# A hybrid decoder layer on 8 cores: the order of the first projections and of the last half's norms, and eleven products of constants

## The chip, the cores and the metric

The kernel runs on all 8 cores of one Trainium2 chip. Each core handles one element of the batch, and the cores exchange nothing. A core has five engines that run side by side and meet at semaphores: TensorE (PE, the matrix products; PEld is its weight load), VectorE (DVE), ScalarE (ACT), GpSimd (POOL) and SyncE (SP). SP and POOL issue the DMA transfers here. The metric is the device time of the slowest core in microseconds, as the median of several runs.

## The reference, cut to what matters

One layer, per batch element: x of 2048 tokens by 1024, 256 memory tokens. Four stages follow one another.

```python
h = rms_norm(x, norm_mix)
q_a, k_a, v_a, q_r, f_r, i_r, g_r = split(h @ w_in)
q_a, k_a = partial_rotary(q_a, pos), partial_rotary(k_a, pos)
att = rms_norm(sliding_window_sink_attention(q_a, k_a, v_a, sinks), att_out_gain)  # window 128
rec = hgrn2_chunkwise(q_r, f_r, i_r, lower_bounds)        # gated recurrence, 4 heads of 128, chunks of 64
rec = rms_norm_head(rec) * hg_out_gain * silu(g_r)
x = x + concat(att, rec) @ w_out
x = x + cross_attention(rms_norm(x) @ w_xq, rms_norm(mem) @ w_xkv) @ w_xo          # 4 heads, 256 keys
x = x + (silu(gate) * up) @ w_down                        # FFN, hidden 2816, in thirds
y = rms_norm(x, norm_final)
```

## The kernel before

**Tiling.** Everything is held transposed, features on the partitions. The 2048 tokens form four groups of 512 (`G`). A normed chunk of x, `H`, is 128 features by 512 tokens; a projection unit is 8 products of 128 by 512, one per chunk of features, into one bank of PSUM (`PS`), and its weights are one tile of 128 by 1024 in a slot of `W`. The mixing stage (attention and recurrence) runs in eight halves of 256 tokens, `half(0)` to `half(7)`; each takes two heads of the recurrence and two attention blocks, and finishes the two heads of the half before. Then come the cross attention, over 16 items of a group and a head (`x_scores`, `x_den`, `x_fill`), and the FFN.

**Order.** Nothing is scheduled by a planner: each engine has a program of its own (`pe_program`, `act_program`, `dve_program`, `pool_program`, `sp_program`), whose order is written out by hand, and waits for semaphores in that order. An engine that waits holds up all that stands behind it.

**Banks.** Projections take banks 0, 1 and 2 in turn (`dense`); a product into a bank waits until the reader of the bank's last content has given it back. Bank 3 is for the sums of norms: a sum is a product of squares with a matrix of ones (L425, L742 for attention, L689 for the recurrence), and ScalarE turns it into the root with a logarithm and an exponential (`root`, L963 and L966). Banks 4 to 7 serve attention and recurrence.

**The opening.** SP issues the parameters, the eight chunks of x of group 0 and the positions. ScalarE squares each chunk (L973), TensorE sums them (L425), ScalarE makes the root, and VectorE the eight chunks of `H` (L1334). Ahead of them VectorE does four of the eight steps of the rotary angles (`tables`, L1378 to L1400), after them the other four; ScalarE's two sines (`sin_tables`) come next in its order, and then the copies of the projections in the order of

```python
QKV = ["k", "v", "qr", "q0", "q1", "q2", "q3"]
```

`k` is the keys, `v` the values (token-major, L470), `qr` the rotary features of all query heads, `q0` to `q3` the queries. `swap` is a product with a permutation that the rotary needs (L499); `rope` is VectorE's part (L1408 to L1416). SP then moves the rotated rows into `KA` and `QA` (`rope_rows`), which the first attention scores (L705) wait for. The load of all weights from `wu` (L1794, POOL) starts when chunk 5 of x has landed. Units of `W` 16 to 21 are a ring in the order of `_ring`.

**The last half.** In `half(7)` the cross attention's weights are folded with the keys (`xa`, L562, copied to `W` by ScalarE at L1140 and by VectorE at L1352), along with `wout` of group 2 (L511, added to x by VectorE at L1430). `hg` is a projection of the recurrence (L457), `hg_T`, `hg_U`, `hg_A`, `hg_O` and `hg_SS` its products (L633, L646, L656, L669 with L678, L689); VectorE masks (`hg_am`, L1436), steps the state eight times (`hg_rec`, L1457), gates (`hg_og`, L1468) and scales (`hg_out`, L1479); POOL scales each state (`hg_states`, L1803). Attention is exponential (`swa_exp`, L1088), mask (L1508), product with V and denominators (L723, L731), `swa_den` (L1096, L1100), `swa_att` (L1518), square (`att_sq`), sum (`att_sum`), root (`att_root`), scale (`att_scale`, L1529). `half_norm(7, ...)` makes the chunks of `H` for the cross attention of group 0 (L1334), two at a time between the other work of the half. After half 7 stand the last heads, `x_scores(0)`, and `xb`, which folds the values with the output weights (L583, with `XVT` brought back from memory by SP, L1923). SP brings the last half of x of group 3 at L1871.

Of the kernel before, what the change touches and what calls it, by code (L numbers as in the profile page):

```python
# [241 lines left out]
QKV = ["k", "v", "qr", "q0", "q1", "q2", "q3"]  # L242


def slots(hi):
# [36 lines left out]
def _ring():  # L282
    lst = [(x, 0) for x in QKV[0:6]]
    for hi in range(NHALF):
        lst += ring_units(hi)
    return lst + [("wout", 2, m) for m in range(4, 8)] + [("xo", u) for u in range(6)] + [("wout", 3, m) for m in range(8)]
# [35 lines left out]
class Plan:  # L322
# [45 lines left out]
    def dense(self, key):  # L368

        self.bank[key] = self.turn  # L370
        self.turn = (self.turn + 1) % 3
        return self.bank[key]
# [34 lines left out]
def pe_program(nc, M, P):  # L407
    pe, T, PS = nc.tensor, P.T, P.ps
    ONES, IDENT, PSW = M.ONES, M.IDENT, M.PSW
# [19 lines left out]

    def sums(tag, g, nq):  # L430
        for c in range(8):
            one_sum(tag, g, c, nq)

# [404 lines left out]

    pe.wait_ge(*T["in_cst"].at(0))
    sums("n1", 0, 4)  # L840
    for x in QKV:
        qkv(x, 0)
        if x == "v":
            swap("k", 0)
        if x == "q0":
            swap("qr", 0)
# [12 lines left out]
    hg_A(15)  # L859
    hg("g", 15)  # L860
    x_scores(0)
    hg_U(15)
    hg_O(14)
    xb(0)
    hg_O(15)
    xb(1)
    att_sum(7)
    hg_SS(14)
# [88 lines left out]
def act_program(nc, M, P):  # L957
# [151 lines left out]
    def att_root(hp):  # L1109
        root(("att", hp), 3, P.ra, M.RA, 256, 1.0 / 512)  # L1110
# [61 lines left out]
    def half(hi):  # L1172
# [37 lines left out]
        swa_exp(n0, 0)  # L1210
        slot(hi, 3)
        hg_exp(a)
        swa_exp(n0, 1)
        slot(hi, 4)
        hg_exp(b)
        swa_exp(n1, 0)
        slot(hi, 5)
        swa_den(n0)
        if hi > 0:
            att_root(hi - 1)  # L1220
# [19 lines left out]
    norm_root("n1", 0)  # L1240
    sin_tables(0)
    for x in QKV:
        if x == "v":
            va_copy(0)
        else:
            qc_copy(x, 0)
# [7 lines left out]
    att_sq(7)  # L1254
    hg_silu("g", 15)
    x_exp(0)
    hg_o2(14)
    xb_copy(0)
    hg_o2(15)
    xb_copy(1)  # L1260
    att_root(7)
    xb_copy(2)
# [62 lines left out]
def dve_program(nc, M, P):  # L1325
# [224 lines left out]
    def half(hi):  # L1550
# [30 lines left out]
        slot(hi, 4)  # L1581
        if hi != 1:
            half_norm(hi, ALL[0:2])
# [3 lines left out]
        hg_gate(b)  # L1587
        if hi != 1:
            half_norm(hi, ALL[2:4])
        swa_att(n0)  # L1590
        swa_mask(n1, 1)
        slot(hi, 6)
        if hi != 1:
            half_norm(hi, ALL[4:6])
# [3 lines left out]
        if hi > 0:  # L1598
            hg_out(c)
        if hi != 1:  # L1600
            half_norm(hi, ALL[6:8])
# [28 lines left out]
    for hi in range(NHALF):  # L1630
        half(hi)

    wout(2, 4)
    wout(2, 5)
# [4 lines left out]
    hg_am(15)  # L1639
    for k in range(4):  # L1640
        hg_rec(15, 2 * k, 2 * k + 2)
        att_scale(6, k)
    hg_og(14)
    xb_copy(0)
    hg_og(15)
    xb_copy(1)
    for hh in range(4):
        att_scale(7, hh)
    xb_copy(2)
# [136 lines left out]
def pool_program(nc, M, P):  # L1786
# [51 lines left out]
    pool.dma_start(out=M.CB[:, :, :].rearrange("p a b -> p (a b)"), in_=M.cst[:, :]).then_inc(*T["in_cst"].tick(0))  # L1838
    pool.wait_ge(*T["in_x05"].at(0))
    for x in QKV:  # L1840
        load((x, 0))
# [9 lines left out]
    pool.wait_ge(*P.qa.take("xw", 3))  # L1851
    for u in (6, 7):
        load(("xo", u))
    hg_states(14)
    for u in range(2, 6):
        load(("xo", u))
# [10 lines left out]
def sp_program(nc, M, P):  # L1867
# [49 lines left out]
    for s in (4, 5):  # L1917
        sp.wait_ge(*P.w[s].take("xk", held(s)))
    sp.dma_start(out=M.W[:, 4:6, :], in_=M.kvs[:, 0:2048].rearrange("p (a b) -> p a b", a=2)).then_inc(*T["in_xk"].tick(0))
    sp.wait_ge(*T["pe_att"].at(("av", 15)))  # L1920
    x_load("3", 3, 3, 1)
    sp.wait_ge(*P.att[0].take("xv", 2))
    sp.dma_start(out=M.XVT[:, :, :].rearrange("p a b -> p (a b)"), in_=M.kvs[:, 2048:4096]).then_inc(*T["in_xv"].tick(0))  # L1923
    for p, (g, t0, nt) in enumerate(FIN):
# [153 lines left out]
```

## Time and profile before

| | us |
|---|---|
| median of 3 runs | 978.28 (977.96 to 978.54) |
| the profiled execution's own time | 977.35 |
| its span, slowest core (core 5) | 976.3 |
| spans of the eight cores | 973.7 to 976.3 |
| TensorE busy | 925.9 (95%) |
| VectorE, ScalarE, GpSimd busy | 500.6, 423.0, 153.4 |

The span runs from the first to the last instruction of one core. Busy times are of the slowest core. A product has a tail, so the durations of products that follow each other overlap: what one occupies is the distance of starts. The granted clock of TensorE is a share of 2.4 GHz; 0.50 is 1.2 GHz.

### The profile page before, as it was taken

Reading aid. Unit: us, or ns where it says so; the run is one execution under the profiler, and the core shown is the slowest. Engines: PE = TensorE matmul, PEld = TensorE weight load, DVE = VectorE, ACT = ScalarE, POOL = GpSimd, SP = SyncE. Lnnn points to the kernel's source line nnn. Section 1 sums busy time; section 2 is a strip of 40 time slices with the busy share of each in tenths; the row PEclk is TensorE's granted clock in tenths of the full one; section 3 lists DMA queues with packets and bytes.
Section 4 is the critical chain, followed back from the end, with each engine's and each line's share of the span. In section 5 each row is a group of like instructions: output and inputs, shape, how many; then the busy total and the mean of one; then the engine's idle time right before and its main releaser. Section 6 shows DMA issues by size and latency. Waiting matters only on the chain.

```text
span 976.3 us, 17099 instructions; the slowest of 8 cores (973.7 to 976.3 us)
## 1 busy us (share of the span) xinstructions
PE 925.9 (95%) x5205; PEld 450.3 (46%) x5205; DVE 500.6 (51%) x909; ACT 423.0 (43%) x739; POOL 153.4 (16%) x311
## 2 busy tenths in 40 slices
PE   4888999999999789999999999999999999999996
PEld 1444475456456344444444444444444444444444
DVE  4268678597585766677683222332111342112377
ACT  3488877977878646555542111000111001111343
POOL 5113343223223241100020000100000000000000
PEclk9989999999999999999999999999999999999999
DMA  9994398653561774300237212221223221000036
GB/s 179 171 231 104 63 133 251 100 88 99 115 88 38 148 120 76 54 1 1 44 54 119 40 28 42 41 38 29 34 44 44 41 38 20 2 0 1 1 117 228
DMA packets 41557, 74.87 MB, mean 77 GB/s; under 512 B 3968, under 2 KB 9856, under 8 KB 41344
## 3 DMA queue, kind: packets, MB, share of 16 engines
q0 software_dynamic: 25488, 45.82, 31.3%
q1 hardware_dynamic: 15984, 27.96, 8.7%
q8 instruction: 48, 0.79, 0.3%
q14 instruction: 37, 0.30, 0.1%
HBM read 109.48 MB, written 9.44 MB: 122 GB/s over the span
## 4 chain that ended last, share of the span: by engine, by line
PE 86%; DVE 5%; issue 3%; ACT 2%; DMA 2%; SPq 0%; DVEq 0%; ACTq 0%; POOL 0%; POOLq 0%
PE PS L933 31%; PE PS L511 16%; PE PS L457 12%; PE PS L815 6%; PE PS L601 5%; PE PS L903 4%; PE PS L470 3%; PE PS L705 1%; PE PS L544 1%; DVE X L1773 1%; PE PS L723 1%; DMA T<-pos 1%; DVE H L1334 1%; PE PS L731 1%; PE PS L425 1%
## 5 line engine op out<-in xcount | busy, mean ns | idle before, releaser
L933 PE MATMUL PS<-HTF,W 128*128 128x512 bf16 x1408 | 304.9, 379 | 0.7 <-DVE HTF L1334 0.7
L933 PEld LDWEIGHTS PS<-HTF,W 128*128 128x128 bf16 x1408 | 137.7, 98 | 167.2 <-issue 1.4
L1299 ACT ACTIVATE GS<-PS 128x512 f32<-128x512 f32 x88 | 52.5, 597 | 345.2 <-PE PS L933 345.2
L1794 POOL DMA_DIRECT2D W<-wu x174 | 92.9, 550 | 556.8 <-PE PS L933 186.6
L1744 DVE TENSOR_TENSOR HID<-PS,GS 128x512 bf16<-128x512 f32 x88 | 60.9, 692 | 230.3 <-PE PS L933 229.2
L457 PE MATMUL PS<-H,W 128*128 128x512 bf16 x576 | 141.5, 389 | 10.1 <-DVE H L1334 5.9
L511 PE MATMUL PS<-HID,W 128*128 128x512 bf16 x480 | 103.9, 379 | 0.0
L1421 DVE TENSOR_TENSOR X<-PS,X 128x512 f32<-128x512 f32 x96 | 66.0, 691 | 72.2 <-PE PS L511 59.2
L457 PEld LDWEIGHTS PS<-H,W 128*128 128x128 bf16 x576 | 54.2, 99 | 76.2 <-issue 23.5
L511 PEld LDWEIGHTS PS<-HID,W 128*128 128x128 bf16 x480 | 47.0, 98 | 56.6
L1803 POOL TENSOR_SCALAR SGB<-ST,LG 128x128 bf16<-128x128 f32 x112 | 46.3, 414 | 102.3 <-DVE ST L1457 91.6
L601 PE MATMUL PS<-XO,W 128*128 128x512 bf16 x256 | 59.8, 379 | 0.6 <-DVE XO L1670 0.6
L815 PE MATMUL PS<-H,W 128*128 128x512 bf16 x256 | 58.2, 379 | 1.2 <-DVE H L1334 1.2
L903 PE MATMUL PS<-HID,W 128*128 128x512 bf16 (+1 forms) x280 | 50.3, 336 | 0.7 <-DVE X L1764 0.6
L1334 DVE SCALAR_TENSOR_TENSOR H<-X,PRM,NR 128x512 bf16<-128x512 f32 x64 | 44.6, 746 | 2.6 <-ACT NR L966 2.3
L470 PE MATMUL PS<-W,H 128*128 128x128 bf16 x640 | 41.9, 229 | 0.2 <-DVE X L1430 0.2
L470 PEld LDWEIGHTS PS<-W,H 128*128 128x128 bf16 x640 | 40.0, 104 | 3.2 <-issue 2.1
L815 PEld LDWEIGHTS PS<-H,W 128*128 128x128 bf16 x256 | 25.0, 98 | 31.9 <-issue 2.3
L601 PEld LDWEIGHTS PS<-XO,W 128*128 128x128 bf16 x256 | 24.9, 98 | 30.0 <-issue 2.1
L903 PEld LDWEIGHTS PS<-HID,W 128*128 128x128 bf16 x280 | 27.0, 98 | 23.0 <-issue 1.3
L1457 DVE SCALAR_TENSOR_TENSOR ST<-ST,LG,PS 128x128 f32<-128x128 f32 x96 | 33.1, 345 | 8.1 <-POOL SGB L1803 3.1
L1311 ACT ACTIVATE FQ<-X 128x512 bf16<-128x512 f32 (+1 forms) x40 | 21.2, 542 | 33.4 <-DVE X L1764 27.1
(144 smaller groups left out, 1044.9 us busy)
## 6 DMA issues: line engine op xcount, KB each, us to landing
W<-wu POOLq DMA_DIRECT2D x158, 256.0 KB, 5.2
X<-xT SPq DMA_DIRECT2D x12, 1024.0 KB, 10.9
yT<-X SPq DMA_DIRECT2D x6, 1024.0 KB, 4.3
W<-wu POOLq DMA_DIRECT2D x16, 224.0 KB, 3.3
X<-xT SPq DMA_DIRECT2D x8, 256.0 KB, 7.3
yT<-X SPq DMA_DIRECT2D x8, 256.0 KB, 2.2
T<-pos SPq DMA_DIRECT2D x4, 256.0 KB, 7.1
MEMX<-memT SPq DMA_DIRECT2D x1, 1024.0 KB, 31.4
```

The costliest lines, as they stand in the source:

```text
L457: mm = pe.matmul(M.PS[pb][:, :], lhsT=w[:, c * 128:(c + 1) * 128], rhs=h[:, c, :], start=c == 0, stop=c == 7)
L470: mm = pe.matmul(M.PS[pb][:, tt * 128:(tt + 1) * 128], lhsT=h[:, c, tt * 128:(tt + 1) * 128], rhs=w[:, c * 128:(c + 1) * 128], start=c == ...
L511: mm = pe.matmul(M.PS[pb][:, :], lhsT=w[:, c * 128:(c + 1) * 128], rhs=src(c), start=c == 0, stop=c == nk - 1)
L601: mm = pe.matmul(M.PS[pb][:, :], lhsT=M.W[:, BSLOT[c], m * 128:(m + 1) * 128], rhs=M.XO[g % 2][:, c, :], start=c == 0, stop=c == 7)
L815: mm = pe.matmul(M.PS[pb][:, :], lhsT=M.W[:, ASLOT[c], a0:a0 + 128], rhs=M.H1[g % 2][:, c, :], start=c == 0, stop=c == 7)
L903: mm = pe.matmul(M.PS[pb][:, 0:n], lhsT=w[:, c * 128:(c + 1) * 128], rhs=M.HID[:, c, g * G + t0:g * G + t0 + n], start=c == 0, stop=c == l ...
L933: mm = pe.matmul(M.PS[pb][:, :], lhsT=w[:, c * 128:(c + 1) * 128], rhs=M.HTF[g][:, c, :], start=c == 0, stop=c == 7)
L1299: act.activation(out=M.GS[pair % 2][:, :], in_=M.PS[pa][:, :], func=AF.Silu).then_inc(*T["act_gate"].tick())
L1334: dve.scalar_tensor_tensor(out=dst[:, c, 0:ncol], in0=src[:, c, 0:ncol], scalar=M.PRM[:, col:col + 1], in1=M.NR[:, 0:ncol], op0=ALU.mult, ...
L1421: dve.tensor_tensor(out=M.X[g][:, m, :], in0=M.PS[pb][:, :], in1=M.X[g][:, m, :], op=ALU.add).then_inc(*T["dve_x"].tick(key))
L1744: dve.tensor_tensor(out=M.HID[:, jj, g * G:(g + 1) * G], in0=M.PS[pa + 1][:, :], in1=M.GS[pair % 2][:, :], op=ALU.mult).then_inc(*T["dve_m ...
L1794: pool.dma_start(out=dst, in_=M.wu[unit_of(key), :, 0:n]).then_inc(*T["w%d" % s].tick())
```

## The change

It has three parts.

1. *The opening.* The order of the first group's projections becomes `k`, `qr`, `v`, `q0` to `q3` (`QKV0`), with a fixed bank for each and for the two swaps, outside the turn of banks 0 to 2. ScalarE copies `k` and `qr` before its sines. TensorE issues eleven products of a constant matrix with constants (`warm`) between the sums of the norm, two after the first, two after the second and seven after the last; nothing reads their result. The weight loads wait for chunk 3 of x instead of 5.
2. *The last half and what follows it.* In half 7, ScalarE does the exponentials of the recurrence and the second pair of scores ahead of the copy of `v` 15, and the attention root ahead of the denominators. VectorE's eight norm chunks leave half 7 and stand right behind it, followed by the four `att_scale` of half 6. `att_sum(7)` and `hg_U(15)` go ahead of `x_scores(0)`, `att_root(7)` ahead of `x_exp(0)`, `att_scale(7)` ahead of `hg_og(14)`.
3. *Two transfers.* SP brings `XVT` ahead of the last half of x of group 3, and POOL issues the weights `xo` 2 and 3 ahead of the states of head 14.

```diff
+QKV0 = ["k", "qr", "v", "q0", "q1", "q2", "q3"]
+BANK0 = {"k": 0, "qr": 1, "v": 2, "q0": 7, "q1": 4, "q2": 2, "q3": 3}
+SWAP0 = {"k": 5, "qr": 6}
@@ _ring
-    lst = [(x, 0) for x in QKV[0:6]]
+    lst = [(x, 0) for x in QKV0[0:6]]
@@ Plan.dense
+        if key[0] in QKV and key[1] == 0:
+            self.bank[key] = BANK0[key[0]]
+            return self.bank[key]
+        if key[0] == "swap" and key[2] == 0:
+            self.bank[key] = SWAP0[key[1]]
+            return self.bank[key]
@@ pe_program
+    def warm(n):
+
+        for _ in range(n):
+            pe.matmul(M.PS[7][:, :], lhsT=ONES, rhs=M.CB[:, 2:6, :].rearrange("p a b -> p (a b)"), start=True, stop=True)
...
-    sums("n1", 0, 4)
-    for x in QKV:
+    for c in range(8):
+        one_sum("n1", 0, c, 4)
+        warm({0: 2, 1: 2, 7: 7}.get(c, 0))
+    for x in QKV0:
         qkv(x, 0)
+        if x == "qr":
+            swap("k", 0)
         if x == "v":
-            swap("k", 0)
-        if x == "q0":
             swap("qr", 0)
...
     hg("g", 15)
+    att_sum(7)
+    hg_U(15)
     x_scores(0)
-    hg_U(15)
     hg_O(14)
     xb(0)
     hg_O(15)
     xb(1)
-    att_sum(7)
@@ act_program, half
-        slot(hi, 3)
-        hg_exp(a)
-        swa_exp(n0, 1)
+        if hi < 7:
+            slot(hi, 3)
+            hg_exp(a)
+            swa_exp(n0, 1)
+        else:
+            hg_exp(a)
+            swa_exp(n0, 1)
+            slot(hi, 3)
         slot(hi, 4)
         hg_exp(b)
         swa_exp(n1, 0)
+        if hi == 7:
+            att_root(hi - 1)
         slot(hi, 5)
         swa_den(n0)
-        if hi > 0:
+        if 0 < hi < 7:
             att_root(hi - 1)
@@ act_program
     norm_root("n1", 0)
-    sin_tables(0)
-    for x in QKV:
+    for x in QKV0:
         if x == "v":
+            sin_tables(0)
             va_copy(0)
...
     hg_silu("g", 15)
+    att_root(7)
     x_exp(0)
...
-    att_root(7)
     xb_copy(2)
@@ dve_program, half: four times
-        if hi != 1:
+        if hi not in (1, 7):
             half_norm(hi, ALL[0:2])
@@ dve_program, after the halves
+    half_norm(7, ALL)
+    for hh in range(4):
+        att_scale(6, hh)
     wout(2, 4)
     wout(2, 5)
...
     hg_am(15)
-    for k in range(4):
-        hg_rec(15, 2 * k, 2 * k + 2)
-        att_scale(6, k)
+    hg_rec(15, 0, 8)
+    for hh in range(4):
+        att_scale(7, hh)
     hg_og(14)
     xb_copy(0)
     hg_og(15)
     xb_copy(1)
-    for hh in range(4):
-        att_scale(7, hh)
@@ pool_program
-    pool.wait_ge(*T["in_x05"].at(0))
-    for x in QKV:
+    pool.wait_ge(*T["in_x03"].at(0))
+    for x in QKV0:
         load((x, 0))
...
-    for u in (6, 7):
+    for u in (6, 7, 2, 3):
         load(("xo", u))
     hg_states(14)
-    for u in range(2, 6):
+    for u in (4, 5):
         load(("xo", u))
@@ sp_program
+    sp.wait_ge(*P.att[0].take("xv", 2))
+    sp.dma_start(out=M.XVT[:, :, :].rearrange("p a b -> p (a b)"), in_=M.kvs[:, 2048:4096]).then_inc(*T["in_xv"].tick(0))
     sp.wait_ge(*T["pe_att"].at(("av", 15)))
     x_load("3", 3, 3, 1)
-    sp.wait_ge(*P.att[0].take("xv", 2))
-    sp.dma_start(out=M.XVT[:, :, :].rearrange("p a b -> p (a b)"), in_=M.kvs[:, 2048:4096]).then_inc(*T["in_xv"].tick(0))
```

## Rows read from the trace of the kernel before

**Rows 1.** The cores: span and mean granted clock.

```profile
core 1: 975.4 us, clock 0.990
...
core 5: 976.3 us, clock 0.987
```

**Rows 2.** Core 5 by stretch: length, engines' busy time, clock, DMA share, GB/s.

```profile
0.00:50.00 50.00, 32.85 (x155) 14.58 (x156) 15.35 (x33) 21.40 (x34) 16.39 (x34) 0.97 1.00 175
...
600.00:700.00 100.00, 100.00 (x465) 45.30 (x463) 31.14 (x45) 7.76 (x13) 7.40 (x15) 1.00 0.26 39
...
310.00:372.00 62.00, 52.52 (x332) 0.94 0.71 122
```

**Rows 3.** TensorE's timeline in the opening: start, us, line, tiles, count, idle before.

```profile
18.43 5.11 PE L457 MATMUL PS<-H,W 128*128 128x512 bf16 x8 [3.67 <-DVE H L1334]
23.34 3.60 PE L470 MATMUL PS<-W,H 128*128 128x128 bf16 x32
28.99 0.38 PE L499 MATMUL PS<-KA,CB 128*128 128x512 bf16 x1 [2.05 <-ACT KA L1013]
...
35.00 12.25 PE L457 MATMUL PS<-H,W 128*128 128x512 bf16 x56
47.85 0.50 PE L705 MATMUL PS<-QA,KA 64*128 64x512 bf16 x2 [0.61 <-DMA QA<-QC]
48.28 1.96 PE L470 MATMUL PS<-W,H 128*128 128x128 bf16 x32
```

**Rows 4.** Granted clock: stretch, length, TensorE busy, clock, DMA share, GB/s.

```profile
80.30:84.80 4.50, 2.26 (x6) 1.00 0.02 7
84.80:88.20 3.40, 3.26 (x20) 0.50 0.14 12
...
361.30:364.70 3.40, 3.40 (x15) 0.50 0.71 122
```

**Rows 5.** The chain in the opening: start, us, what.

```profile
6.16 8.76 DMA T<-pos
...
41.09 6.52 DMA QA<-QC
```

**Rows 6.** ScalarE's timeline in the opening.

```profile
25.70 1.28 ACT L1022 ACT_TABLE_LOAD   x1 [9.46 <-DVE COS L1400]
```

**Rows 7.** VectorE's timeline in the opening.

```profile
17.43 5.39 DVE L1334 SCALAR_TENSOR_TENSOR H<-X,PRM,NR 128x512 bf16<-128x512 f32 x8 [0.30 <-issue]
```

**Rows 8.** TensorE's waits, 310 to 372 us: sum, times, longest; core 5, last row core 4.

```profile
PE PS L669 <- DVE EB L1462: 2.0, 1, 2.0
PE PS L457 <- DVE X L1430: 1.9, 1, 1.9
PE PS L689 <- ACT RA L963: 1.8, 2, 1.1
PE PS L562 <- DVE W L1352: 1.3, 2, 0.9
PE PS L705 <- ACT E L1088: 1.1, 1, 1.1
PE PS L583 <- DVE W L1352: 0.7, 2, 0.4
...
PE PS L583 <- DMA XVT<-kvs: 2.0, 1, 2.0
```

**Rows 9.** VectorE's timeline after the last half.

```profile
345.83 0.34 DVE L1457 SCALAR_TENSOR_TENSOR ST<-SC,EB,PS 128x128 f32<-128x128 f32 x1
...
349.52 0.15 DVE L1462 COPY EB<-LG 128x1 f32<-128x1 f32 x1
...
360.02 1.28 DVE L1352 CAST W<-PS 128x512 bf16<-128x512 f32 x2
```

**Rows 10.** Landing of x halves: two issued at 42 us, one at 331.

```profile
DMA to landing us min/median/max: 17.1/22.5/27.8
...
DMA to landing us min/median/max: 8.8/8.8/8.8
```

More of the change, by code:

```diff
@@ L428, in one_sum @@
             PS[3].fill((tag, g), T["pe_sum"])
-    def sums(tag, g, nq):
-        for c in range(8):
-            one_sum(tag, g, c, nq)
+    def warm(n):
+        for _ in range(n):
+            pe.matmul(M.PS[7][:, :], lhsT=ONES, rhs=M.CB[:, 2:6, :].rearrange("p a b -> p (a b)"), start=True, stop=True)
     def half_sums(hi, cs):
@@ L1587, in half @@
         hg_gate(b)
-        if hi != 1:
+        if hi not in (1, 7):
             half_norm(hi, ALL[2:4])
@@ L1592, in half @@
         slot(hi, 6)
-        if hi != 1:
+        if hi not in (1, 7):
             half_norm(hi, ALL[4:6])
@@ L1599, in half @@
             hg_out(c)
-        if hi != 1:
+        if hi not in (1, 7):
             half_norm(hi, ALL[6:8])
```

## The prediction

> **What bounds the kernel now.** I read the views in this order: the spans of the cores, the busy time by stretch, TensorE's timeline and the chain in the opening, its waits around the last half, and VectorE's timeline there.
>
> The spans lie close together, from 973.7 to 976.3 us; the slowest core, core 5, has the lowest mean granted clock and core 1 is at 975.4 [rows 1]. From 500 us on TensorE has hardly a gap and from 600 none (the stretch from 600 to 700 stands for three like it), so nothing that moves there costs or gives anything, and what is won earlier is kept: the end comes earlier by just that [rows 2]. There are two holes in TensorE's time. The first 50 us hold 32.85 us of work, and 310 to 372 us holds 52.52 of 62, so 9.5 us idle [rows 2]. The change edits just these two places.
>
> In the opening, the reader is to see the following [rows 3 to 7]. The products of `k` (L457) are paced by VectorE [rows 3], which delivers a chunk of H each 0.66 us (8 in 5.39) [rows 7]. `v` (L470) takes 3.60 us for 32 products; such a unit takes 1.96 at 48 us. Then TensorE idles 2.05 us until ScalarE has copied `k`, because the copy stands behind the sine tables (table load at 25.70 [rows 6]), and those behind VectorE's angle steps. After that pause the granted clock is 0.50, the 1.2 GHz level, from 30.2 to 33.6 us; core 5 has three more such stretches of 3.4 us, from 84.8, 337.4 and 361.3, of which two stand in the rows, and one of 6.8 us from 54.1 [rows 4]. From 35.00 seven units run densely (12.25 us, 1.73 each), and the first scores come at 47.85.
>
> **The opening, part by part.** The granted clock reads 1.00 before 27 us, but `v` at 113 ns per 128 columns, against 61 at 48 us, is the 1.2 GHz level; durations decide here.
>
> *Weights from chunk 3 on.* The weight loads wait for x chunk 3 instead of 5. The chunks come some 0.65 us apart, so the loads start about 1.3 us earlier. Positions land at 14.92 [rows 5], VectorE turns them in four steps until 17.1, and H starts at 17.43 [rows 7], although the norm's root is ready at 16.23. So positions, not x, set the start of H, and now weight packets run beside them. Cost between 0 and 1.3 us (all of the head start taken from them); I take 0.6, half. Beside it: the Trainium skill (DMA: Bandwidth & Descriptors, Queues, rings and completion order) says each engine takes turns packet by packet between the queues that it has work for. By that the half would be right; it speaks against this part of the change.
>
> *Eleven products of constants.* At the 1.2 GHz level a 512-column product occupies 0.43 us (0.58 with its tail). Two behind the first sum (7.15) and two behind the second (9.08) end before the next chunk is squared, or delay a sum by at most 0.5 us while three chunks are still to come; seven behind the last sum take 3.0 us, from 14.6 to 17.6, inside the wait for H (14.76 to 18.43). Cost: nothing; without that cover 4.7 us. Gain: `k` stays paced by VectorE at either level, so only its last product and what follows can win. A row with the same pattern is the `k` of the second group: at full clock, a product each 0.66 us from 80.3 to 84.8, 2.26 us busy in 4.5, and then 0.50 granted from 84.8 to 88.2 [rows 4]. I take it that this happens again: `qr`, behind the paced `k`, runs at 1.2 GHz for some 2.7 to 3.4 us, whatever the constants did. Their gain is bounded by 0 and 1.7 (3.4 us at half rate); I take 0. The Trainium skill (TensorE: Matmul & The Clock Gate, What's actually happening) puts it that the throttled state is the default and activity lifts it. By it alone the constants would leave the opening at full rate, the 1.7 us of the first rival.
>
> *New order `k`, `qr`, `v`, with the tables behind the copies.* With H 0.6 us later: `k` ends at 24.1; `qr` at 27.2 (6 products at 0.43, 2 at 0.22); swap `k` 27.4; `v` to 29.3; swap `qr` 29.5; `q0` 31.3; seven units more to 43.4. Before, they ended at 47.25. Banks: `q2` needs `v`'s bank at 33.0; ScalarE copies `qr` at 27.8, loads the table (1.28), does both sines until 30.3 and copies `v` by 30.9. The first `f` needs `k`'s bank at 36.5; the rope frees it at 31.1. So no wait for a bank. Gain: 47.25 less 43.4, 3.8. The rope's rows: the last is issued 4 us earlier and takes the 6.52 us of now [rows 5], landing at 43.6; ScalarE reaches its first exponential only 2.5 us after the scores (its table load at 48.01 and two logarithms stand ahead), so that landing hides. I book 4.0 with 0.2 for bank waits gone; bounds 2 and 5.8.
>
> *Does it survive?* DMA is full (share 1.0) until some 77 us. The second half of group 1's x takes 27.8 us from issue at 42.85 [rows 10], landing at 70.64, and ScalarE squares it at 70.80; but behind these squares ScalarE then waits for gate products, a good 1 us of slack. Its issue stands behind the rope's rows and moves 4 us too. I book no loss.
>
> **Around the last half, part by part.** TensorE's waits there sum to 9.4 us [rows 8].
>
> - Exponentials ahead of the copy of `v` 15: ScalarE no longer waits for that copy's product (1.53 us idle). Removes 1.1 (L705).
> - The root of the attention norm ahead of the denominators frees bank 3: removes 1.1 of the 1.8 at L689. The sum and root of half 7 put ahead of x_scores remove the other 0.7, and the logarithm's table load (1.28) with them, which exp shares.
> - Norm chunks taken out of half 7: eight at 0.70, 5.6 us of VectorE. The copies of `xa` come earlier: removes 1.3 (L562) and 1.1 of the 1.9 at L457.
> - They stand behind half 7 instead, with four att_scale (1.7), so 7.1 us ahead of the add of wout(2,4). I follow VectorE: half 7 now ends at 338.26; in the new order the second denominators come 3.1 us earlier (the waits of 1.1, 1.1 and 0.9 ahead of them gone) and the 1.4 us of norm chunks behind them go, so about 333.7. Then 7.1 + two adds 1.3 + mask 0.6 + eight steps 3.85 (now 345.83 to 349.67 [rows 9]) + adds 1.2 + mask 0.6 + eight steps 3.85 + att_scale 1.7 + gate 0.7 + first copy 0.6 end at 355.2. Now that copy ends at 360.7 [rows 9], 5.5 later. VectorE is thus the bound of this stretch; it has no gap left, where it now idles 4.6 and 3.2 us.
> - TensorE's new waits: wout(2,7) for the bank of wout(2,4), 0.7; hg_U(15) and x_scores for VectorE's steps, 0.6; xb(1) for that first copy, and small ones behind it, 1.9. Gone are also the 2.0 at L669 and 0.7 at L583, and the 1.6 to 2.0 that cores 0 and 4 wait for XVT in their place [rows 8], since x_scores now lies ahead.
>
> Sum: removed 1.1 + 1.8 + 1.3 + 1.1 + 2.0 + 0.7 = 8.0, new 3.2: 4.8, and with 0.2 of small waits 5.0. Bounds: 2, if the denominators come no earlier, and 8, if no new wait comes.
>
> *Transfers.* XVT is no longer behind x's last half, and still goes only once wout(2,7) is done; it lands in 5.1 us now, against some 8 us of work before xb. The last half of x waits for it: issued near 343.7 instead of 330.99, needed by the first add of wout(3), near 367. It takes 8.8 us now [rows 10]; 23 are free. The two weights moved ahead of the states on GpSimd need wout(2,4) and (2,5), done by 338, before the first state near 343. Nothing for either.
>
> *Clock.* Cores 5 and 6 have 0.50 granted at 337.4 to 340.8 and at 361.3 to 364.7, each behind one of the waits that go [rows 4, 8]; cores 3 and 7 one such stretch, cores 0, 1, 2 and 4 none. Each costs 1.7. Core 5 would come to 976.3 - 9.0 - 3.4 = 963.9, core 1 to 975.4 - 9.0 = 966.4; the slowest of eight decides: 966.4. The profiled execution's own time is 1.05 above its span, and the median of the three runs 0.93 above that time: 968.4.
>
> **The rivals.** (a) *The constants hold the full clock through `qr` and `v`*: 1.7 less, 966.7. For it: 3 us of dense work right ahead of `k`. Against: [rows 4]. (b) *The opening's gain is lost in DMA*: positions 1.3 later and x's second half late, 1 us of gain left: 971.4. For it: full queues until 77 us; against: the slack named. (c) *VectorE holds the last half*: with half 7's end hardly earlier, 7.1 us of norm and scaling lie ahead of wout(2,4)'s bank; gain 1 instead of 5: 972.4. For it: no gap left. Against: its 5.6 us came out of the half. The last x transfer at the 27.8 us of the opening would cost 4.5 and give about the same, 972.9. (d) *A lower granted clock*: with holes closed in one place, new short ones (xb(1), wout(2,7)) are each followed by 1.2 GHz stretches, 1.7 us apiece; from seven more on the slowest core on the result is slower, 980.3. For it: two waits of 2 us did this on core 5. Against: cores 0, 1, 2 and 4 had the same waits and no such stretch. (e) *Nothing*: both places off the path; about 978. Against: 500 to 900 us without a gap.
>
> **How the numbers follow.** Forecast 0.55, (a) 0.13, (b) 0.12, (c) 0.11, (d) 0.05, (e) 0.04. A measurement tells 0.2% (2 us) from no change. Faster: all but (d) and (e), 0.91; same 0.04; slower 0.05. The range reaches from 964 (a with an opening of 5.8 and more at the end) to 973 (b, c).
>
> **What would show it.** Right: no wait of L499 for ScalarE near 29 us; first scores near 43.5; H starting near 18.0; VectorE without a gap from 333 to 355; x_scores(1) near 362 on core 5 (now 370.4). Wrong: scores after 45.5; squares of group 1 waiting for x; TensorE waiting over 2 us at wout(2,7), or over 3 at xb(1).

## The result and the profile after

The change takes the kernel from 978.28 us (median of the three runs shown above) to 968.39 us (median of four, 967.70 to 969.09), a ratio of 0.9899 with a 95% interval of 0.9881 to 0.9916. Now and then a run is some per cent longer, mostly with the cores of one die at a lower granted clock; such runs, a fourth one of the kernel before with 1051.48 us among them, are left out of the medians and ratios here and below. The profiled execution took 968.7 us; its cores span 964.6 to 967.7 us where they spanned 973.7 to 976.3.

The cores of the kernel after, which answer to [rows 1]:

```profile
core 1: 966.6 us, clock 0.989
...
core 5: 967.7 us, clock 0.990
```

Core 1 is 8.8 us shorter and core 5 is 8.6. Core 5 by stretch, columns as in [rows 2]:

```profile
0.00:50.00 50.00, 34.20 (x174) 14.73 (x174) 19.38 (x40) 26.21 (x43) 16.71 (x34) 0.97 0.97 179
305.00:367.00 62.00, 54.91 (x372) 28.27 (x369) 45.45 (x87) 40.86 (x74) 19.06 (x40) 0.97 0.80 128
350.80:354.20 3.40, 3.25 (x8) 1.20 (x9) 1.38 (x3) 1.03 (x2) 0.00 (x0) 0.50 1.04 201
```

The hole around the last half is shorter: 62 us now hold 54.91 us of TensorE's work, 2.4 more than the same length did in [rows 2]. The third row is the one stretch of 1.2 GHz that core 5 has left there; it had two.

TensorE's timeline of the opening on core 5, which answers to [rows 3]:

```profile
15.27 2.18 PE L443 MATMUL PS<-CB 128*128 128x512 bf16 x7
18.83 0.86 PE L468 MATMUL PS<-H,W 128*128 128x512 bf16 x3 [1.38 <-DVE H L1354]
...
21.97 0.38 PE L468 MATMUL PS<-H,W 128*128 128x512 bf16 x1 [0.29 <-DVE H L1354]
22.63 3.59 PE L468 MATMUL PS<-H,W 128*128 128x512 bf16 x9 [0.29 <-DVE H L1354]
26.01 0.63 PE L510 MATMUL PS<-KA,CB 128*128 128x512 bf16 x1
26.44 2.00 PE L481 MATMUL PS<-W,H 128*128 128x128 bf16 x32
...
28.49 13.98 PE L468 MATMUL PS<-H,W 128*128 128x512 bf16 x64
42.66 0.50 PE L716 MATMUL PS<-QA,KA 64*128 64x512 bf16 x2 [0.20 <-DMA QA<-QC]
```

L443 are the seven constants behind the last sum, L468 the units of 512 columns, L510 the swaps, L481 `v`, L716 the first scores. The wait of 2.05 us ahead of the first swap is gone, `qr` follows `k` without a gap (nine products of L468 in one row: the last of `k` and the eight of `qr`), and `v` takes 2.00 us where it took 3.60. The table load now stands behind the copy of `qr`, as ScalarE's timeline shows:

```profile
26.91 1.28 ACT L1035 ACT_TABLE_LOAD   x1
```

TensorE's waits around the last half, which answer to [rows 8]: of core 5 (sum, times, longest), and the first of core 0.

```profile
PE PS L594 <- DMA XVT<-kvs: 2.2, 1, 2.2
PE PS L573 <- DMA W<-wu: 0.9, 1, 0.9
PE PS L522 <- DVE X L1450: 0.8, 1, 0.8
PE PS L657 <- DVE EB L1482: 0.7, 1, 0.7
...
PE PS L826 <- DVE X L1450: 0.4, 1, 0.4
...
PE PS L594 <- DMA W<-wu: 1.5, 1, 1.5
```

Every wait for VectorE or ScalarE of 1.1 us or more in [rows 8] is gone. The wait of xb for XVT is not: it stood on six of the eight cores before (1.3 to 2.0 us) and stands on four after (0.7 to 2.2), core 5 now among them. Beside it, xb (L594) waits for a weight of `xo` on four cores, which it did on none before, and L573 in the half itself on some.

The medians over the eight cores of the two profiled executions tell where the time came from. The columns are starts in us, the last the end.

| | H | first scores | first product of xa | second x_scores | end |
|---|---|---|---|---|---|
| before | 17.4 | 47.5 | 309.0 | 369.0 | 975.1 |
| after | 18.0 | 43.5 | 305.2 | 359.5 | 965.5 |
| difference | 0.6 | -4.0 | -3.8 | -9.5 | -9.6 |

From the first product of xa to that of the cross attention's denominators (`x_den`) it was 63.6 us on the four cores without a stretch of 1.2 GHz near 337 or 360. After, it is 59.1 to 60.5 us (median 59.9) on the seven without one, and 61.6 on core 5.

### The profile page after: what moved, and what is told of

It is laid out like the page before. It is cut to its first block, busy times and chain, and to the rows that moved or that the text cites. A ratio compares the mean times of both kernels' runs of the same rounds, so it can differ in the third digit from the quotient of the medians.

```text
span 967.7 us, 17121 instructions; the slowest of 8 cores (964.6 to 967.7 us)
## 1 busy us (share of the span) xinstructions
PE 921.7 (95%) x5216; PEld 448.7 (46%) x5216; DVE 501.0 (52%) x909; ACT 422.6 (44%) x739; POOL 153.3 (16%) x311
## 4 chain that ended last, share of the span: by engine, by line
PE 83%; DMA 6%; DVE 5%; issue 3%; ACT 2%; SPq 1%; DVEq 0%; POOL 0%; ACTq 0%; POOLq 0%
PE PS L946 31%; PE PS L522 15%; PE PS L468 10%; PE PS L826 5%; PE PS L612 5%; PE PS L916 4%; PE PS L481 3%; DMA X<-xT 3%; DVE H L1354 2%; DMA W<-wu 1%; PE PS L716 1%; DMA XVT<-kvs 1%; DVE X L1794 1%; PE PS L555 1%; PE PS L734 1%
## 5 line engine op out<-in xcount | busy, mean ns | idle before, releaser
L468 PE MATMUL PS<-H,W 128*128 128x512 bf16 x576 | 137.5, 382 | 6.6 <-DVE H L1354 5.4
L1441 DVE TENSOR_TENSOR X<-PS,X 128x512 f32<-128x512 f32 x96 | 66.0, 690 | 72.2 <-PE PS L522 59.2
L468 PEld LDWEIGHTS PS<-H,W 128*128 128x128 bf16 x576 | 53.6, 98 | 69.0 <-issue 15.3
L826 PE MATMUL PS<-H,W 128*128 128x512 bf16 x256 | 58.2, 379 | 1.6 <-DVE H L1354 1.2
L481 PE MATMUL PS<-W,H 128*128 128x128 bf16 x640 | 40.3, 225 | 0.2 <-DVE X L1450 0.2
L481 PEld LDWEIGHTS PS<-W,H 128*128 128x128 bf16 x640 | 38.6, 101 | 3.6 <-issue 2.6
```

The lines of the kernel that those rows point to most:

```text
L468: mm = pe.matmul(M.PS[pb][:, :], lhsT=w[:, c * 128:(c + 1) * 128], rhs=h[:, c, :], start=c == 0, stop=c == 7)
L481: mm = pe.matmul(M.PS[pb][:, tt * 128:(tt + 1) * 128], lhsT=h[:, c, tt * 128:(tt + 1) * 128], rhs=w[:, c * 128:(c + 1) * 128], start=c == ...
L826: mm = pe.matmul(M.PS[pb][:, :], lhsT=M.W[:, ASLOT[c], a0:a0 + 128], rhs=M.H1[g % 2][:, c, :], start=c == 0, stop=c == 7)
L1441: dve.tensor_tensor(out=M.X[g][:, m, :], in0=M.PS[pb][:, :], in1=M.X[g][:, m, :], op=ALU.add).then_inc(*T["dve_x"].tick(key))
```

## The experiments

Twelve kernels were run in three groups, each beside the kernel before on the same chip (978.97, 979.54 and 979.06 us). Ratios are to that kernel, with the 95% interval; they are estimated from all the runs and can differ from the ratio of the two medians by up to 0.7 thousandths. The kernel after was not in these groups, so what is said against it goes by the ratios. Views and medians over the cores are of one execution of each kernel; the times are of three to seven. "H to scores" is the median over the cores from the start of H to the first scores: 29.9 us before, 25.5 after. "xa to denominators" is the stretch at the end of the last section. It has a median of 64.2 us before and 60.0 after, and of 59.2 to 60.2 in the five kernels below that keep the last half of the kernel after.

### The two places by themselves

**Opening alone.** QKV0, its banks, the constants and the loads from chunk 3 stay; around the last half all is as before.

```
-    att_sum(7)
-    hg_U(15)
     x_scores(0)
+    hg_U(15)
...
+    att_sum(7)
```

> The opening's part of the change alone. Theory (the prediction's sum): the first scores come 4.0 us earlier than in the kernel before, at 43.5 as the median of cores, nothing is lost until the last half, and the time falls by 4.0 (ratio 0.996). Rival (gain lost in DMA): scores earlier by 4, but the first transpose of the second half or the last half earlier by under 2, ratio over 0.998. The stretch from the first xa to the first x_den keeps its 63.6 us or more.

Measured: 975.22 us, 0.9961 (0.9946 to 0.9976). H starts at 17.8, the first scores at 42.9, xa at 305.7, 3.3 us earlier than before. Seven of its cores have a stretch of 1.2 GHz that begins between 332 and 336 us, where two had one near 337 before; its xa to denominators has a median of 65.3 us, 1.1 more than before.

**Last half alone.** The opening is that of before, weights from chunk 5 included.

```
...
-    for c in range(8):
-        one_sum("n1", 0, c, 4)
-        warm({0: 2, 1: 2, 7: 7}.get(c, 0))
-    for x in QKV0:
+    sums("n1", 0, 4)
+    for x in QKV:
         qkv(x, 0)
...
```

> The last half's part and the moved transfers alone. Theory: xa to x_den shrinks as in the changed kernel, from 63.6 (65.2 as the median with the slow stretches) to about 59.7, and the time falls by 4 to 5.5 (ratio 0.9945 to 0.996); together with the opening alone the two sum to the whole 1.0%. Rival: the two parts need each other, and the sum of the two alone misses the whole by over 2 us.

Measured: 974.42 us, 0.9953 (0.9938 to 0.9968). xa to denominators has a median of 60.1 us (58.6 to 62.1). The slowest core waits longest for XVT (here xb is L584):

```profile
PE PS L584 <- DMA XVT<-kvs: 2.7, 1, 2.7
```

The two parts add up: the product of the ratios is 0.9914, the whole 0.9899 and within the intervals. The opening gives 3.9 thousandths and the last half 4.7, some 4 and 5 us: about half each, as predicted.

### The opening taken apart

**No constants.**

```
     for c in range(8):
         one_sum("n1", 0, c, 4)
-        warm({0: 2, 1: 2, 7: 7}.get(c, 0))
```

> The changed kernel without the eleven products. Theory (the paced k costs the full clock whatever the constants did): scores at 43.5 as with them, within 0.7 us, the time within 0.1%. Rival (constants hold or bring the full clock): qr and v run at 113 ns per 128 columns, no or later full clock, scores 1.7 us or more later, ratio to before 0.9917 or above.

Measured: 969.98 us, 0.9907 (0.9894 to 0.9921); scores at 43.8, H to scores 25.4 us against 25.5 with them.

**Loads from chunk 5 again.**

```
-    pool.wait_ge(*T["in_x03"].at(0))
+    pool.wait_ge(*T["in_x05"].at(0))
```

> The changed kernel with the weight loads waiting for chunk 5 of x again. Theory: positions land 0.6 us earlier, H starts at 17.4 instead of 18.0 (median of cores), scores up to 0.6 earlier; k is not held by its weights by more than 0.5. Rival: the early start matters, k waits for its weights, and the scores come 0.5 or more later.

Measured: 968.52 us, 0.9891 (0.9875 to 0.9907). H starts at 16.9 and the scores come at 42.4, each 1.1 us earlier. But the time does not move. H to scores is 24.7 us; what the clock has to do with that follows below.

**Order alone.** Both edits together: no constants, loads from chunk 5. What is left of the opening is the order, the banks and the tables behind the copies.

> The changed kernel with neither the eleven products nor the earlier start of the weights: of the opening only the order, banks and tables are left. Theory (the order is the whole gain of the opening, the other two cancel or cost): H at 17.1 as the median, scores at 42.5 to 43.2, ratio within 0.1% of the changed kernel or below it. Rival: constants and early weights carry part of the gain, ratio 0.992 or more.

Measured: 969.72 us, 0.9906 (0.9893 to 0.9919); H at 17.8, H to scores 25.6 us, xa at 305.0. The order by itself thus has the whole gain of the opening within what the runs can tell. The 1.1 us of H that the run before showed are not there again, with the same wait for chunk 5. Over all profiled executions the positions land at a median of 14.4 to 15.4 us with chunk 5 (five kernels) and 15.0 to 15.8 with chunk 3 (nine), and the first weight lands between 17.6 and 18.6 either way. The earlier issue therefore brings nothing that shows; whether it costs some 0.4 us of H stays open.

**One constant behind each of the first seven products of `k`.** TensorE idles there while VectorE makes the next chunk.

```
+            if key == ("k", 0) and c < 7:
+                warm(1)
```

> The changed kernel with one more constant product behind each of the first seven products of k, so that TensorE is not left idle for half of each step of H. Theory (what costs the clock is that k is paced by VectorE with TensorE idle between): the granted clock stays 1.00 on cores where the constants had brought it up, qr and v run at 1.95 us and less, and the scores come 1 to 2 us earlier than 43.5. Rival (the clock falls for another reason, or the fillers hold k up): scores at 43.5 or later.

Measured: 968.30 us, 0.9886 (0.9872 to 0.9900); scores at 42.6 with H at 18.3, so H to scores is 24.5, 1.0 us less than after. This run and the next rows show what the clock does behind `k`. First core 4 of the kernel after by windows: ahead of `k`, in it, and behind it.

```profile
14.00:18.80 4.80, 4.15 (x9) 1.12 (x9) 2.67 (x6) 2.27 (x4) 4.80 (x10) 1.00 1.05 176
18.90:22.20 3.30, 1.97 (x6) 0.55 (x6) 3.30 (x6) 0.00 (x0) 3.30 (x7) 1.00 1.12 170
22.30:25.60 3.30, 3.02 (x8) 0.99 (x8) 2.99 (x7) 0.59 (x1) 0.71 (x2) 0.50 1.08 165
```

TensorE's timeline of the same core, constants and the first product of `k`:

```profile
15.56 3.19 PE L443 MATMUL PS<-CB 128*128 128x512 bf16 x7
18.91 0.38 PE L468 MATMUL PS<-H,W 128*128 128x512 bf16 x1 [0.15 <-issue]
```

Then core 6 of this run, in `k` with the gaps filled and behind it:

```profile
18.50:24.00 5.50, 4.11 (x14) 0.93 (x15) 5.50 (x9) 0.00 (x0) 4.05 (x8) 1.00 1.08 173
24.00:30.00 6.00, 5.95 (x51) 3.74 (x53) 2.81 (x6) 4.17 (x6) 0.00 (x0) 1.00 1.10 169
```

Ahead of `k` the granted 1.00 is not the speed: seven constants in 3.19 us are 0.43 us each, which is the 1.2 GHz level. But the first product of `k` takes 0.38 us by itself, the full clock (0.58 is the lower one), so on this core the constants have brought the clock up just in time. `k` is then busy for 1.97 of 3.30 us, and what follows is granted 0.50. With the gaps filled (4.11 of 5.50 busy) it stays at 1.00. TensorE's timeline of that core shows the same in durations:

```profile
24.00 2.12 PE L468 MATMUL PS<-H,W 128*128 128x512 bf16 x9
```

That is the last product of `k` and all eight of `qr` at about 0.22 us each; after, the like row on core 5 took 3.59. One core does not make the rule, though. From the last product of `k` to the last of `qr` it takes 1.74 us where all of `qr` is at full clock, and 3.37 us where none is. In the kernel after it is 2.82 to 3.37 us on all eight cores; with the gaps filled it is 1.73 to 1.74 on all eight. Counted in the same way over the profiled executions with the new order of the opening:

| | cores with all of `qr` at full clock |
|---|---|
| kernel after | 0 of 8 |
| seven other kernels with constants, gaps not filled | 15 of 56 |
| no constants (two kernels) | 1 of 16 |
| gaps filled (two kernels) | 16 of 16 |

Five of the 15 are in the run with chunk 5, hence its 24.7 us from H to scores. And filled gaps bring the clock back more than they keep it: only on cores 6 and 7 of this run is all of `k` at full clock, on the other six a part of its products takes 0.58 us or more before the rest takes 0.38.

The ratio leans the same way as these rows, but its interval overlaps that of the kernel after by most of its length.

### Around the last half

**ScalarE's part undone.** The exponentials stand behind the copy of `v` 15 again, and the root of the attention norm behind the denominators.

```
-        if hi < 7:
-            slot(hi, 3)
-            hg_exp(a)
-            swa_exp(n0, 1)
-        else:
-            hg_exp(a)
-            swa_exp(n0, 1)
-            slot(hi, 3)
+        slot(hi, 3)
+        hg_exp(a)
+        swa_exp(n0, 1)
...
-        if hi == 7:
-            att_root(hi - 1)
...
-        if 0 < hi < 7:
+        if hi > 0:
```

> The changed kernel with ScalarE's order in the last half as before (copy of v 15 ahead of the exponentials, attention root behind the denominators). Theory (each swap removes 1.1 us of wait): the waits of 1.1 at the scores (exponential) and 1.1 at the recurrence's sum (root) come back, the half ends 2.2 us later, and VectorE, which bounds what follows, too; xa to x_den 2 us longer than 59.9. Rival: hidden behind VectorE's chain or the transfers, under 0.7 us.

Measured: 971.53 us, 0.9930 (0.9917 to 0.9942), so 3.1 thousandths of the time (3 us) more than after. On every core these two waits are back:

```profile
PE PS L700 <- ACT RA L976: 1.1, 1, 1.1
PE PS L716 <- ACT E L1101: 1.1, 1, 1.1
```

They are the two terms of 1.1 us of the prediction, and xa to denominators is 62.0 us instead of 60.0.

**Norm chunks in half 7 again.** The first of the two edits stands at four places.

```
-        if hi not in (1, 7):
+        if hi != 1:
             half_norm(hi, ALL[0:2])
...
-    half_norm(7, ALL)
```

> The changed kernel with VectorE's eight norm chunks back inside the last half. Theory (VectorE is the bound behind the half in either place): the waits at wout(2,7) and at the recurrence's state product vanish (0.8 and 0.7), but 1.3 for VectorE's copies of xa and 1 at the last gate projection come back; xa to x_den 60 to 62 against 59.9. Rival (moving the norms is the gain): xa to x_den 63 or more. Second rival (it cost): under 59.4.

Measured: 973.42 us, 0.9943 (0.9927 to 0.9959), 4.4 thousandths more than after. The waits of core 1, the slowest of it, and a window of that core:

```profile
PE PS L594 <- DMA W<-wu: 2.5, 1, 2.5
PE PS L468 <- DVE X L1450: 1.9, 1, 1.9
PE PS L573 <- DVE W L1372: 1.9, 2, 1.6
```

```profile
334.60:338.00 3.40, 3.26 (x8) 1.17 (x9) 2.77 (x6) 0.00 (x0) 1.40 (x3) 0.51 0.96 115
```

The 1.9 at L468 and 1.6 to 1.9 at L573 are back on all eight cores; they are the 1.9 and 1.3 of [rows 8]. Five of the cores also have a stretch at 1.2 GHz that begins between 332 and 336 us, and three one that begins between 324 and 329; no core of the kernel after has one there. Each is worth 1.7 us by the rule of the prediction (half of 3.4). In xa to denominators the median rises by only 1.1 us (61.1), since VectorE is then ahead behind the half and other waits shrink; the slowest core has 64.9. So this edit is worth about 4 us of time, of which waits and clock stretches are seen and no single wait has the sum. Part of the lateness of this execution lies elsewhere: its median core reaches xa at 306.8, 1.6 us later than after, and the norm chunks stand behind that.

**x ahead of XVT again.** SyncE's order of before, with all else as after.

```
-    sp.wait_ge(*P.att[0].take("xv", 2))
-    sp.dma_start(out=M.XVT[:, :, :].rearrange("p a b -> p (a b)"), in_=M.kvs[:, 2048:4096]).then_inc(*T["in_xv"].tick(0))
     sp.wait_ge(*T["pe_att"].at(("av", 15)))
     x_load("3", 3, 3, 1)
+    sp.wait_ge(*P.att[0].take("xv", 2))
+    sp.dma_start(out=M.XVT[:, :, :].rearrange("p a b -> p (a b)"), in_=M.kvs[:, 2048:4096]).then_inc(*T["in_xv"].tick(0))
```

> The changed kernel with SyncE's two transfers in the old order (the last half of x at the product of attention block 15, then the values). Theory (XVT is slowed by company: the x half right behind it and the weights): with x issued near 325 it has landed before XVT starts, XVT lands in 6 us or less instead of 7.9, and the first xb waits 1 to 2 us less on the cores where it waited; in return the weights of the last half land later, and waits for them grow by about 1. Net within 1 us of the changed kernel. Rival (the move was worth it): xa to x_den longer than 59.9 by 1 us or more.

Measured: 973.26 us, 0.9936 (0.9922 to 0.9949). x's half is issued at 325.1 and has landed at 338.6 (medians), before XVT starts on every core, and still XVT took 9.7 us (median). My theory that x's half beside it slows it, which asked for at most 6, is wrong. Its landing on the slowest core, and the wait that follows from it there:

```profile
DMA to landing us min/median/max: 11.9/11.9/11.9
```

```profile
PE PS L594 <- DMA XVT<-kvs: 4.9, 1, 4.9
```

All eight cores wait for XVT, 1.4 to 4.9 us. What else moved while XVT was under way tells why. The queue of the weights (packets, MB, share of 16 engines) in the 11.9 us of this core, and in the 9.6 us of core 5 of the kernel after:

```profile
q0 software_dynamic: 839, 1.52, 82.2%
...
q0 software_dynamic: 415, 0.75, 55.8%
```

Over the cores it moved a median of 1.11 MB beside XVT here, 0.51 after, and 0.02 in the next run; XVT landed in 9.7, 7.9 and 5.8 us. The two weights issued last before XVT took 13.9 us here and 9.5 after. So x's half, on its way until 338.6, goes with weights that come late, and it is these that stand beside XVT.

**Two weights behind the states again.** GpSimd's order of before.

```
-    for u in (6, 7, 2, 3):
+    for u in (6, 7):
         load(("xo", u))
     hg_states(14)
-    for u in (4, 5):
+    for u in range(2, 6):
         load(("xo", u))
```

> The changed kernel with the weights xo 2 and 3 issued behind the states of head 14 again. Theory: two loads fewer run beside XVT, which lands in some 6.5 us instead of 7.9; but xo 2 and 3 are issued some 9 us later and land after 352, so the wait moves to xb(1); net within 0.7 us. Rival: xo 2 and 3 hold xb(1) by 2 us or more, and the time is over 0.2% longer.

Measured: 974.04 us, 0.9945 (0.9931 to 0.9959). XVT now lands in 5.8 us (median), and it is the weight that is late, 1.2 to 4.3 us at xb. On core 1:

```profile
PE PS L594 <- DMA W<-wu: 4.0, 1, 4.0
```

**x only once XVT has landed.**

```
+    sp.wait_ge(*T["in_xv"].at(0))
     sp.wait_ge(*T["pe_att"].at(("av", 15)))
     x_load("3", 3, 3, 1)
```

> The changed kernel with the last half of x issued only when XVT has landed (issue near 346 instead of 341). Theory (XVT and the weights xo 2 to 5 are held by the megabyte of x beside them): XVT lands in some 6 us, as it did when the two weights were away, and the waits of the first two xb for XVT and weights (1 to 2.2 us on six of eight cores) fall under 0.7; x lands by 359, ahead of the first add at 364; xa to x_den 59 or less as the median, and the time 1 us under that of the changed kernel. Rival (x comes too late, or it is the weights alone that crowd): x_den no earlier, or a wait of x's add.

Measured: 968.49 us, 0.9895 (0.9882 to 0.9908). XVT takes 7.9 us as before the edit, so x beside it is not what slows it; the weights' queue moved 0.75 MB in its time instead of 0.51 and took the room. What x's half does slow is the last weights of `xo`: the two issued behind XVT land in 7.7 us instead of 10.6 (medians), the waits for a weight at xb are gone, xa to denominators falls from 60.0 to 58.6, and XVT's own wait stays, 0.7 to 1.8 us on four cores. The time can't be told from that of the kernel after. Nor can the cores: over the four executions of each kernel the median core ends at 965.3 us on average, and at 965.0 in the kernel after.

**Together.** Chunk 5, the filled `k`, and x behind XVT's landing.

> Three edits on top of the change: weight loads wait for chunk 5, a constant product behind each of the first seven of k, and the last half of x after XVT has landed. Theory: 1.1 us from the positions, 0.9 from the clock, 1 from XVT: some 3 us under the changed kernel, ratio 0.986 to 0.988. Rival: the terms do not add, as the earlier opening runs into the second half of group 1's x; ratio over 0.989.

Measured: 968.36 us, 0.9893 (0.9879 to 0.9908). The parts are there in the trace: scores at 42.1, all of `qr` at full clock on all cores, xa to denominators 58.7, and a median core that ends at 963.7 us instead of 965.5. The slowest core is far behind it:

```profile
core 1: 964.2 us, clock 0.990
core 2: 963.5 us, clock 0.993
core 3: 966.8 us, clock 0.992
```

The time is that of the kernel after. The 1.8 us of the median core are mostly those of two single executions: over the four of each kernel it ends at 964.4 us on average instead of 965.0, and the slowest core 0.1 us earlier. No version that was run beats it by what can be measured.

## Why the prediction was right, and where it was not

The time, 968.39, is at the 968.4 that was forecast, with the direction and the two places right. The sum met it partly by errors that cancel. The slowest core's span was put at 966.4 and is 967.7, 1.3 more. Against it, the median was put 0.93 above the profiled execution and came 0.3 below it. Core 1 was put at 966.4 and came at 966.6, but core 5 at 963.9 and came at 967.7: that core 1 was named as the slowest hid a miss of 3.8 us on the core that is. (The sign given for core 5, the second x_scores near 362, came at 361.8, but 362 leaves out the 3.4 us of clock that the 963.9 takes off.)

**The opening** came out term by term but for one reason given. H at 18.0 and scores at 43.5 were both forecast. The wait for the copy of `k` is gone and the order alone carries the gain. The constants were booked at nothing: H to scores is 25.4 and 25.6 us without them and 25.5 with. The reason given, a paced run and then 0.50 as in the second group [rows 4], holds for this execution: the record falls to 0.50 in or right behind `k` on six of eight cores, and on cores 0 and 7 every product of `k` takes 0.58 or 0.59 us, so that the constants had not lifted the clock at all. As it was put, "whatever the constants did", it is too strong: in the other kernels with constants all of `qr` ran at full clock, as rival (a) has it, on 15 of 56 cores, and without constants on 1 of 16. The Trainium skill (TensorE: Matmul & The Clock Gate, What's actually happening) says that activity lifts the clock from a throttled default; the 16 of 16 cores with filled gaps agree. In the ratios, the pairs with and without constants differ by 0.8 and 1.5 thousandths with overlapping intervals; a gain of about 1 us is not excluded. The 0.6 of H was met in the medians and its cause (weight packets beside the positions) was not settled. Of the 4.0 at the scores 3.8 are left at xa, so x's second half was not late: rival (b) did not come.

**The last half** was mis-sized: 5.0 booked, 3.7 measured (63.6 to 59.9, over the cores without a stretch at 1.2 GHz). Core 5 went from 66.8 to 61.6, 5.2 where 8.4 was booked with its two stretches. Most of the working holds. These rows of VectorE on core 5 are the end of half 7, its norm and scaling, the first and the last of the states' steps, and the first copy:

```profile
330.58 0.68 DVE L1499 TENSOR_TENSOR REC<-SG,RO 128x512 bf16<-128x512 f32 x1
331.18 5.38 DVE L1354 SCALAR_TENSOR_TENSOR H<-X,PRM,NR 128x512 bf16<-128x512 f32 x8
336.48 1.67 DVE L1549 SCALAR_TENSOR_TENSOR ATT<-AT,PRM,RA 128x256 bf16<-128x256 f32 x4
...
339.86 0.34 DVE L1477 SCALAR_TENSOR_TENSOR ST<-SC,EB,PS 128x128 f32<-128x128 f32 x1
...
350.75 0.74 DVE L1488 SCALAR_TENSOR_TENSOR SG<-PS,PRM,SG 128x512 f32<-128x512 f32 x1
352.92 0.69 DVE L1372 CAST W<-PS 128x512 bf16<-128x512 f32 x1 [1.43 <-PE PS L594]
```

VectorE has no gap over 0.2 us from 331.2 to 351.5, as forecast: 333 to 355, which was reckoned without the 3.8 of the opening. Its first copy ends at 353.6. Two sizes were missed: measured from xa, half 7 ends for VectorE 3.7 us earlier than before (25.8 us behind xa, was 29.5) where 4.6 was worked out, and the first copy ends 1.8 us later than forecast (48.2 and 46.4 us behind xa). The wait forecast for wout(2,7), 0.7, is 0.8; those ahead of hg_U(15) and x_scores, 0.6 together, are 0.7 and 0.4. The two waits for ScalarE are worth what was booked, by the run that brings them back. Rival (c) did not come.

**The step that failed is "Transfers: Nothing for either."** Before its first copy VectorE now idles 1.43 us on core 5, because TensorE is late and not the other way: of the 1.9 us that were booked for xb waiting for VectorE 0.2 came there, and a wait for DMA took their place. On core 4, where xb waits for no transfer, 1.4 of them came. XVT was costed at the 5.1 us of core 5's trace. After:

```profile
DMA to landing us min/median/max: 9.6/9.6/9.6
```

Its median over the cores went from 7.1 to 7.9 us, so core 5 was the most favourable row to read it from. The two weights that moved ahead of the states are GpSimd's last issues before XVT's, which goes at 340.9. GpSimd's timeline, core 5:

```profile
334.33 0.53 POOL L1815 DMA_DIRECT2D W<-wu  x1 [1.26 <-PE PS L522]
336.06 0.53 POOL L1815 DMA_DIRECT2D W<-wu  x1 [1.20 <-PE PS L522]
```

With them back behind the states XVT took 5.8 us. The DMA issues of core 5 from 325 to 356 us (count, KB each, median us to landing):

```profile
W<-wu POOLq DMA_DIRECT2D x11, 256.0 KB, 8.2
X<-xT SPq DMA_DIRECT2D x1, 1024.0 KB, 15.1
...
XVT<-kvs SPq DMA_DIRECT2D x1, 512.0 KB, 9.6
```

Six of the eight cores wait at xb for XVT, a weight or both, 1.0 to 2.5 us in all, and three at L573 for a weight (0.9), where nothing was booked. The two that do not, cores 3 and 4, have 59.1 and 59.3 us from xa to the denominators, against a median of 59.9: so some 0.7 of the 1.3 us that are missing go to transfers at xb. The rest goes with waits of some 0.4 us each that the sum did not have, for ScalarE's copies at xa (L573) and at xb (L594). The Trainium skill (DMA: Bandwidth & Descriptors, Queues, rings and completion order) says that the engines alternate packet by packet between queues that have work; the 5.8 against 7.9 us of XVT agree, with 0.02 and 0.51 MB of weights beside it, and it should have been weighed for this transfer too, not for the positions alone. That the cover of "some 8 us" would be used up was to be read before: VectorE's gain and ScalarE's pull xb forward by as much as they are worth, so XVT and the weights for it are next in line. How much each order matters, once that is so, shows in its undoing: 3.7 thousandths for XVT ahead of x and 4.6 for the two weights. They are conditions of the gain, not free moves. The four undoings of the last half cost 3.1 to 4.6 thousandths each and 1.6% together, against 0.47% for the whole half alone. They are not shares of the gain: with x ahead of XVT alone undone, the wait for XVT is 4.9 us, where the old kernel with the same order had at most 2.0.

**The clock.** The stretches at 337 and 361 us went, on all cores that had them (5, 6 and, near 360, 3 and 7), and one came, on core 5 at 350.8, behind the wait for weights and XVT. So 1.7 of the 3.4 us were taken back there. Rival (d) was right in its mechanism, on one core once, and not in its size. In the runs without constants and with chunk 5 two cores each have such a stretch, beginning between 349 and 353 us, behind waits of 2.0 to 2.7 us for XVT.

**The last x transfer** took 15.1 us on core 5 and not 8.8. It still hides, as 23 us were free. What it does beside that is hold the last two weights of `xo` (10.6 us to landing, 7.7 without it), which showed in the stretch from xa and not in the time.

## What to carry to other kernels

Closing a wait on an engine pulls every later transfer's due time forward by the same amount: cost the transfers that are next against the new due time, and from the spread over all cores, not from the core with the best row. A reordered queue that looks free on the old schedule can be a condition of the gain on the new one. Products of constants ahead of a paced run left TensorE at full clock behind it on 15 of 64 cores; the same products inside the gaps of that run did so on 16 of 16, though here that was worth only about 1 us that the time did not show. A median core of one execution is not a gain: look whether it holds over the others. And a sign of the clock is the length of the products, not the record alone.

## What the runs showed of the hardware

- Landing times go with what the other queue moves meanwhile: the same 512 KB took a median of 5.8 us with 0.02 MB of weights beside it, 7.9 with 0.51 and 9.7 with 1.11; single cores spread from 4.6 to 11.9. Over 112 cores (fourteen executions) the two correlate with 0.85, though a longer landing also leaves the other queue more time; that the weights are a cause is shown by the run that moves them.
- Weight loads that were issued some 1.3 us earlier did not land earlier (first weight at 18.0 with chunk 3, 17.9 with chunk 5).
- The paced `k`, one product of 512 columns each 0.66 us, lost the full clock or never had it on all eight cores of the kernel after, although seven dense products stood right ahead of it; in seven kernels alike in this, all of `qr` behind it ran at full clock on 15 of 56 cores. With one more product in each gap it did on 16 of 16.
- A granted 1.00 in the record can stand beside the lower level: on core 4 of the kernel after seven products took 0.43 us each in a window that reads 1.00. On cores 0 and 7 no stretch of 0.50 is on record near `k`, and each of its products took 0.58 or 0.59 us.
- The slowest of eight cores sets the time, and it is not the same one in each execution: in the four of the kernel after it was core 5, 0, 6 and 3.
